# The inverse of a chunk's triangular matrix, level by level: products, copies and additions on 32 of 64 columns

**Profile.** How to read it: one execution, slowest core, us unless ns; L and a number is a source line. 1 busy time by engine, 2 the same in 40 slices (tenths; PEclk the granted TensorE clock), 3 DMA queues, 4 the chain that set the end, 5 groups by cost and what they waited for, 6 DMA issues and landing times.

```text
span 1082.4 us, 17414 instructions; the slowest of 8 cores (1069.1 to 1082.4 us)
## 1 busy us (share of the span) xinstructions
PE 1027.1 (95%) x7518; PEld 825.6 (76%) x7518; DVE 605.3 (56%) x665; ACT 518.6 (48%) x609; POOL 78.4 (7%) x90
## 2 busy tenths in 40 slices
PE   6999999999999989899999998789999999989997
PEld 5888888888888788677778776578877877767875
DVE  4332323232221475754553573289888889777885
ACT  5232323232211443553435253477777777866773
POOL 0000000000000220132212141000000000000000
PEclk9999999999999999989997999799999999999999
DMA  6323232323222244120111044469999999767993
GB/s 214 117 78 137 78 117 78 117 78 117 78 93 102 78 139 126 62 101 20 42 52 57 13 143 152 168 219 332 346 347 324 340 342 349 260 233 283 332 339 130
DMA packets 28091, 182.16 MB, mean 168 GB/s; under 512 B 4151, under 2 KB 4935, under 8 KB 6894
## 3 DMA queue, kind: packets, MB, share of 16 engines
q1 hardware_dynamic: 28014, 181.04, 48.6%
HBM read 179.17 MB, written 1.86 MB: 167 GB/s over the span
## 4 chain that ended last, share of the span: by engine, by line
PE 79%; DVE 8%; ACT 6%; issue 4%; DMA 3%; SPq 0%; ACTq 0%; DVEq 0%
PE ps L526 63%; DVE w_lo L495 4%; ACT w_hi L479 3%; PE ps L1832 2%; DMA raw<-in_panels 1%; DMA x<-in_panels 1%; PE ps L536 1%; PE ps L1814 1%; PE ps L781 1%; PE ps L1823 1%; PE ps L1462 1%; ACT junk L630 1%; PE ps L1422 1%; PE ps L2393 1%; PE ps L657 1%
## 5 line engine op out<-in xcount | busy, mean ns | idle before, releaser
L495 DVE TENSOR_TENSOR w_lo<-raw,w_hi 128x2048 fp32r<-128x2048 f32 (+1 forms) x95 | 199.0, 2106 | 135.1 <-ACT w_hi L479 135.0
L479 ACT ACTIVATE w_hi<-raw 128x2048 fp32r<-128x2048 f32 (+1 forms) x96 | 165.3, 1734 | 185.3 <-PE ps L526 183.2
L526 PE MATMUL ps<-act_hi,w_hi 128*128 128x512 f32 (+2 forms) x504 | 191.1, 379 | 5.8 <-DVE act_lo L671 4.1
L526 PE MATMUL ps<-act_lo,w_hi 128*128 128x512 f32 (+2 forms) x504 | 188.4, 374 | 0.0
L526 PE MATMUL ps<-act_hi,w_lo 128*128 128x512 f32 (+2 forms) x504 | 188.4, 374 | 0.0
L495 DVE TENSOR_TENSOR w_lo<-act_memory,w_hi 128x2048 fp32r<-128x2048 f32 x56 | 126.5, 2286 | 14.9 <-ACT w_hi L479 14.9
L526 PEld LDWEIGHTS ps<-act_hi,w_hi 128*128 128x128 f32 x504 | 96.9, 192 | 24.5 <-issue 7.5
L526 PE MATMUL ps<-w_hi,m_hi 128*128 128x512 f32 x272 | 110.2, 405 | 3.5 <-DVE w_lo L495 3.5
L526 PEld LDWEIGHTS ps<-act_hi,w_lo 128*128 128x128 f32 x504 | 96.9, 192 | 16.4
L526 PEld LDWEIGHTS ps<-act_lo,w_hi 128*128 128x128 f32 x504 | 97.0, 192 | 16.2 <-issue 0.5
L526 PE MATMUL ps<-w_lo,m_hi 128*128 128x512 f32 x272 | 107.1, 394 | 0.0
(11 more groups left out here) (342 smaller groups left out, 1514.9 us busy)
## 6 DMA issues: line engine op xcount, KB each, us to landing
raw<-in_panels SPq DMA_DIRECT2D x87, 1024.0 KB, 6.5
act_memory<-in_panels SPq DMA_DIRECT2D x56, 1024.0 KB, 10.2
x<-in_panels SPq DMA_DIRECT2D x18, 1024.0 KB, 10.0
x<-in_x SPq DMA_DIRECT2D x4, 512.0 KB, 8.5
k_cache<-in_k_cache SPq DMA_DIRECT2D x2, 1024.0 KB, 6.2
v_cache<-in_v_cache SPq DMA_DIRECT2D x2, 1024.0 KB, 8.2
consts<-in_consts SPq DMA_DIRECT2D x1, 928.0 KB, 7.4
g_post<-in_norm_g SPq DMA_DIRECT2D x1, 512.0 KB, 12.7
```

The source lines that it names most:

```text
L479: ins = act.activation(half_of(hi[hi_slot(i)][:, :], half), half_of(raw_slots[raw_slot(i)], half), ACT.Copy)
L495: ins = dve.tensor_tensor(half_of(lo[slot][:, :], half), half_of(raw_slots[raw_slot(i)], half), half_of(hi[slot][:, :], half).bitcast(F32) ...
L526: mm = pe.matmul(out, left[a], right[b], start=(first and n == 0), stop=(last and n == 2))
```

**Timings so far.**

- device time, median of 3: 1086.97 us (1086.85 to 1148.83)
- the profiled execution's own time: 1084.15 us
- its span, from first to last instruction: 1082.4 us (cores: 1069.1 to 1082.4)
- mean granted TensorE clock of that core: 0.975 of full speed
- TensorE busy: 1027.1 us, 95%
- VectorE busy: 605.3 us, 56%
- ScalarE busy: 518.6 us, 48%
- GpSimd busy: 78.4 us, 7%
- chain that ended last: PE 79%, DVE 8%, ACT 6%, issue 4%, DMA 3%

**Reference program.**

```python
def rwkv7_scan(s0, r, w, k, v, a_, b_):
    def step(s, inp):
        r_t, w_t, k_t, v_t, a_t, b_t = inp
        sa = jnp.einsum('bhij,bhj->bhi', s, a_t)
        s = s * w_t[:, :, None, :] + sa[..., :, None] * b_t[:, :, None, :] + v_t[..., :, None] * k_t[:, :, None, :]
        return s, jnp.einsum('bhij,bhj->bhi', s, r_t)
    xs = tuple(jnp.swapaxes(t, 0, 1) for t in (r, w, k, v, a_, b_))
    s_fin, ys = lax.scan(step, s0, xs)
    return s_fin, jnp.swapaxes(ys, 0, 1)
...
def even_mixer(h, w_in, ...):
    ...
    s_fin, y = rwkv7_scan(s0, r_h, rh(decay), k_mod, v_h, -kk, kk * rh(a))
    ...
    mixed = jnp.concatenate([o_fox.reshape(bsz, t_len, FOX_WIDTH), y.astype(h.dtype)], axis=-1)
    out = mixed @ w_out
```

**Modification.** Three products of each level take and give 32 columns in place of 64: the moving operand is read with a stride that picks the filled columns (runs of 2, 4, 8, 16 and 32 columns with equal gaps for levels 2 to 6), and the result lies densely in PSUM. The copy of ScalarE and both additions of VectorE go by the same 256 in place of 512 columns and write with the stride. The stationary operand keeps 64 columns. As `y1` is itself the stationary operand of `qn`, its unfilled columns must be zero: each level has a `y1` tile of its own, cleared once by GpSimd. Three of them are cleared before the mixer, two after the first `lt3`. To make room, the load of `states_in` is put after a product of the last tile's preparation and ahead of one weight panel, and the receptance uses a small buffer of its own.

```diff
     with ExitStack() as s:
-        states_in = sb("states_in", [P, NS, 256], F32, s)
+        y1_4, y1_2 = (sb(f"y1_{n}", [P, TOK], F32, s)[:, :] for n in (4, 2))
...
+    with ExitStack() as s:
+        y1_5, y1_6 = (sb(f"y1_{n}", [P, TOK], F32, s)[:, :] for n in (5, 6))
...
+        with ExitStack() as late:
+            prev_r = sb("prev_r", [P, 1 + P + AHEAD], F32, late)
...
+        with ExitStack() as late:
+            states_in = sb("states_in", [P, NS, 256], F32, late)
...
-    G, u_tok, q_inv, t_inv, y1, lt_even = (xflat[:, TOK * i:TOK * i + TOK] for i in range(6))
+    G, u_tok, q_inv, t_inv, y1_3, lt_even = (xflat[:, TOK * i:TOK * i + TOK] for i in range(6))
...
+    y1 = {2: y1_2, 3: y1_3, 4: y1_4, 5: y1_5, 6: y1_6}
...
+    def sp_states_in(sp):
+        sp.wait_ge(s_rwe, E["lora_wa", OWN])
+        sp.dma_start(states_in[:, :, :], io["states_in"]).then_inc(s_sin, 16)
...
+        for lv in (2, 3, 4):
+            if lv > 2:
+                pool.wait_ge(s_y1z, lv - 2)
+            pool.memset(y1[lv], 0.0).then_inc(s_y1z, 1)
+        pool.wait_ge(s_y1z, 3)
         pool_gain_rows(pool)
+
+    def pool_last_levels(pool):
+        for c in range(2):
+            pool.wait_ge(s_ev[c], 5)
+        pool.wait_ge(s_rwp, L["lt3", 0])
+        pool.memset(y1[5], 0.0).then_inc(s_y1z, 1)
+        pool.wait_ge(s_y1z, 4)
+        pool.memset(y1[6], 0.0).then_inc(s_y1z, 1)
+        pool.wait_ge(s_y1z, 5)
...
+    def filled(a, lv, bit):
+
+        w = 1 << (lv - 1)
+        return a.rearrange("p (n b w) -> p n b w", b=2, w=w)[:, :, bit, :]
+
+    def of_levels(a, lv):
+        return a.rearrange("p (n w) -> p n w", w=1 << (lv - 1))
+
+    HALF_HEAD = HEAD // 2
+
+    def half_part(n):
+        return slice(HALF_HEAD * n, HALF_HEAD * n + HALF_HEAD)
...
-                mm = pe.matmul(ps[part(c), h, part(j)], lt[rows, part(hh)], t_inv[rows, part(hh)], start=True, stop=True)
+                mm = pe.matmul(of_levels(ps[part(c), h, half_part(j)], lv), lt[rows, part(hh)],
+                               filled(t_inv[rows, part(hh)], lv, 0), start=True, stop=True)
         step(mm, f"y1{lv}", X)
...
-                mm = pe.matmul(ps[part(other(h, c)), 1 + h, part(4 + j)], q_inv[part(c), part(hh)],
-                               y1[part(c), part(hh)], start=True, stop=True)
+                mm = pe.matmul(of_levels(ps[part(other(h, c)), 1 + h, half_part(8 + j)], lv), q_inv[part(c), part(hh)],
+                               filled(y1[lv][part(c), part(hh)], lv, 0), start=True, stop=True)
         step(mm, f"tn{lv}", X)
...
-                mm = pe.matmul(ps[part(c), 3, part(hh)], y1[part(c), part(hh)], q_inv[part(c), part(hh)],
-                               start=True, stop=True)
+                mm = pe.matmul(of_levels(ps[part(c), 3, half_part(hh)], lv), y1[lv][part(c), part(hh)],
+                               filled(q_inv[part(c), part(hh)], lv, 1), start=True, stop=True)
         step(mm, f"qn{lv}", X)
...
-        step(act.activation(y1.rearrange("p (h c) -> p h c", h=2), ps[:, 0:2, 0:256], ACT.Copy), f"y1{lv}", X)
+        if X == 0:
+            act.wait_ge(s_y1z, lv - 1)
+        w = 1 << (lv - 1)
+        step(act.activation(y1[lv].rearrange("p (h n b w) -> p h n b w", h=2, b=2, w=w)[:, :, :, 0, :],
+                            ps[:, 0:2, 0:P].rearrange("p h (n w) -> p h n w", w=w), ACT.Copy), f"y1{lv}", X)
...
-        T = t_inv.rearrange("p (h c) -> p h c", h=2)
-        step(dve.tensor_tensor(T, T, ps[:, 1:3, 256:512], ALU.add), f"tn{lv}", X)
+        w = 1 << (lv - 1)
+        T = t_inv.rearrange("p (h n b w) -> p h n b w", h=2, b=2, w=w)[:, :, :, 0, :]
+        step(dve.tensor_tensor(T, T, ps[:, 1:3, 256:256 + P].rearrange("p h (n w) -> p h n w", w=w), ALU.add), f"tn{lv}", X)
...
-        step(dve.tensor_tensor(q_inv, q_inv, ps[:, 3, :], ALU.add), f"qn{lv}", X)
+        Q = filled(q_inv, lv, 1)
+        step(dve.tensor_tensor(Q, Q, of_levels(ps[:, 3, 0:256], lv), ALU.add), f"qn{lv}", X)
...
-                dve.wait_ge(s_late, LATE)
+                dve.wait_ge(s_sin, 16)
...
+                if X == 0 and lv == 3:
+                    pool_last_levels(pool)
...
-        sp_panels(sp, E0 + 4, EVEN_END + 2)
+        sp_panels(sp, E0 + 4, EVEN_END + 1)
+        sp_states_in(sp)
+        sp_panels(sp, EVEN_END + 1, EVEN_END + 2)
```

More of the change, by code:

```diff
@@ L112 @@
 POINTS = 16
+AHEAD = 2
 SCORES_AT = (24, 30, 40, 46)
@@ L397, in program @@
     s_mhi, s_mlo = sem("fox_hi_done"), sem("fox_lo_done")
+    s_y1z, s_sin = sem("y1_cleared"), sem("states_loaded")
     s_rwd, s_rwa, s_rwe, s_rwp = (sem(f"rwkv_{n}_steps") for n in ("dve", "act", "pe", "pool"))
@@ L966, in program @@
     Q_SCALE = -(HEAD ** -0.5)
-    AHEAD = 2
     BEFORE_OWN = OWN_AT - AHEAD
@@ L988, in sp_mixer_constants @@
         sp.dma_start(lora_g[:, :], io["rw_g2"][0]).then_inc(s_late, 16)
-        sp.dma_start(states_in[:, :, :], io["states_in"]).then_inc(s_late, 16)
         sp.dma_start(sel_streams, io["sel_streams"]).then_inc(s_late, 16)
         sp.dma_start(f_cache[:, :, :], io["f_cache"]).then_inc(s_late, 16)
-    NSMALL, RWC, LATE = 16 * 6, 16 * 2, 16 * 4
+    NSMALL, RWC, LATE = 16 * 6, 16 * 2, 16 * 3
+    def sp_states_in(sp):
+        sp.wait_ge(s_rwe, E["lora_wa", OWN])
+        sp.dma_start(states_in[:, :, :], io["states_in"]).then_inc(s_sin, 16)
     def sp_caches(sp, b):
@@ L1062, in dve_token_shift, with dve_shifted @@
             dve_shifted(dve, i, c, m, pr, OWN_AT, dst, pr, prev[c][:, 0:TOK])
-    def dve_shifted(dve, i, c, m, pr, at, dst, src, before):
-        starts = prev[c][:, at:at + P].rearrange("p (b r) -> p b r", b=NS)[:, :, 0]
+    def dve_shifted(dve, i, c, m, pr, at, dst, src, before, scaled=None):
+        scaled = prev[c] if scaled is None else scaled
+        starts = scaled[:, at:at + P].rearrange("p (b r) -> p b r", b=NS)[:, :, 0]
         dve.wait_ge(s_mx[c], m + 1)
@@ L1372, in act_receptance @@
         act.wait_ge(s_ev[0], 5 + i)
-        act.activation(prev[0][:, 1:1 + P + AHEAD], ps[:, 6, 0:P + AHEAD], ACT.Copy, scale=p_mu[:, i:i + 1])\
+        act.activation(prev_r[:, 1:1 + P + AHEAD], ps[:, 6, 0:P + AHEAD], ACT.Copy, scale=p_mu[:, i:i + 1])\
            .then_inc(s_mx[0], 1)
@@ L1377, in dve_receptance @@
         pr = ps[:, 6, 0:P + AHEAD]
-        dve_shifted(dve, i, 0, 5 + i, pr, AHEAD, r_own[:, i, :], pr[:, AHEAD:AHEAD + P], prev[0][:, AHEAD:AHEAD + P])
+        dve_shifted(dve, i, 0, 5 + i, pr, AHEAD, r_own[:, i, :], pr[:, AHEAD:AHEAD + P], prev_r[:, AHEAD:AHEAD + P], prev_r)
     def pe_values(pe, t, quarter):
```

**Outcome.** The kernel needs nearly the same time, 0.42% more.

| | before | after |
|---|---|---|
| device time, median of 11 runs each | 1086.85 us | 1089.86 us |
| ratio after / before | | 1.0042, 95% interval 1.0022 to 1.0063 |
| profiled execution, its own time | 1084.15 us | 1088.71 us |
| its span (all cores) | 1082.4 us (1069.1 to 1082.4) | 1086.9 us (1073.4 to 1086.9) |
| mean granted clock of the slowest core | 0.975 | 0.964 |

Ratios, intervals and averages over several runs go by the fast executions of each kernel, the medians of the table by all of them, so that their quotient is 1.0028.

The account below looks back on a forecast made before the run. TensorE was taken to bound the kernel between 450 and 662 us. Savings of 8.4 + 2 + 1.5 less 3 us gave about 9 us less, or 1078 us, with a range of 1072 to 1086 us.

Parts of the forecast that it names:

- The 8.4 us for qn: In the 20 qn products between 450 and 662 us: 32 columns bring each from 0.92 to about 0.50 us, saving 8.4 us.
- Where TensorE bounds the kernel: Between 450 and 662 us TensorE was taken as the bound, with the three kinds of product in the chain of waits.
- The 2 us for y1 and tn: In the 36 y1 and tn products: a shorter tail and a little pace save 0.05 us each, 2 us.
- The 1.5 us for copies and additions: VectorE's additions falling to about 0.42 us, ScalarE's copies to 0.38 us; 1.5 us counts where a tile's preparation waits for VectorE.
- The clearings of the y1 tiles and the late load of the states at nothing: Five clearings of 0.53 us on a GpSimd 7% busy, and a load in a queue that waits anyway: no cost.
- The 3 us against it: Set against the savings: some of TensorE's gain turns into waits for split weight panels, 3 us.
- The opposite case, 1090 us: Short-run reading or weight loads set the narrow matmuls' pace; no TensorE gain, new waits and late load cost; over-2%-slower chance 0.02.

**Why the prediction was wrong.**

I forecast 1078 us, about 9 us less than before, and the change took 1089.86 us. Two steps failed: the 8.4 us that the products qn were to save, which came out at nothing, and the clock of TensorE, which had no term in the sum and cost an estimated 6 us.

**The main cause.** The change is slower, 1.0042 of before (1.0022 to 1.0063), because its products stream half of their columns in the same time, and TensorE is then granted its lower clock, half rate, for longer around 560 to 720 us. With all 64 columns streamed again, read in the same order and with the changed copies and additions kept, the kernel took 0.9983 of before (0.9962 to 1.0003), while the change in the same job took 1.0056 (1.0037 to 1.0076). A core was on average at half rate (its half-rate time, 2 x (1 - mean granted clock) x span) for 46.8 us with all columns, 58.6 us with half of them, and 43.4 us in the kernel before. So 12 of the 15 us more go when the width alone is undone; by what the other 3 come isn't shown. A line through the spans and half-rate times of the cores has 0.39 us of span for each us at half rate. Fifteen us are then an estimate of about 6 us; what the change saves at equal clock, about 3 us by such lines for the two kernels, doesn't cover it. The spans of the cores grew by 2.6 us on average (1076.8 to 1079.4 us in that job), that of the slowest core, which is the metric, by 5.5 us (1082.8 to 1088.3 us): the cores don't lose the clock alike.

**Where TensorE bounds the kernel: right.** The products lay on the chain of waits that ended last, before and after, and TensorE had 79% of that chain before and 84% after.

**The 8.4 us for qn: the first step that failed.** I had read that weight loads follow each other at 28 ns on two quarters and at 14 ns on four, about 56 ns for a quarter either way, and concluded that a quarter's stream of 64 moving columns is the limit. It is one of two nearly equal limits. The stationary operand keeps 64 columns, and its load is as long as the stream. qn took 0.92 us before and after, its 32 loads 1.02 us both times. Blocks of small products run by themselves settled it: 64 instructions took 1.94 us on two quarters with 64, 32 or 16 moving columns, 1.82 us with only the stationary columns halved, and 1.09 us with both halved. The gain was 0 instead of 8.4 us. The Trainium skill, page "TensorE: Matmul & The Clock Gate", section "LDWEIGHTS (loading the stationary operand)", puts a load at its columns divided by 1.2 in ns, whatever the rows; for 64 columns that is an estimate of 53 ns, and the trace comes out a little above it, with 1.94 us for 64 loads over two quarters, or about 61 ns for one of a quarter.

**The 2 us for y1 and tn: right in kind, half in size.** I had given them 0.05 us each for a shorter tail and a little pace. They went from 0.62 to 0.60 us, and their weight loads kept their pace (0.56 us for 32 of tn). The starts of the 56 products before and after show about 0.03 us for a product of this sort, some 1 us in all.

**The 1.5 us for copies and additions: their sizes right, their worth small.** VectorE's additions took 0.42 us (0.69 before) and ScalarE's copies 0.39 us (0.60 before). With these and all columns streamed, two kernels measured 0.9995 (0.9972 to 1.0018) and 0.9983 (0.9962 to 1.0003), which is not clear of no gain.

**The clearings of the y1 tiles and the late load of the states at nothing: right.** With only these and the small buffer for the receptance, at full width, the kernel took 1.0006 of before (0.9985 to 1.0027). The clearings took 0.53 us each on an engine that waited anyway.

**The 3 us against it: the wrong cause, and the second step that failed.** I had put them down as waits for split weight panels. But TensorE waited 7.2 us in all for VectorE's part of the panels, before and after (slowest core of each). What came was the clock, which the prediction left out, though the trace of before showed 0.76 of full speed on average from 570 to 600 us and single falls behind 627 us on three of eight cores. After the change every core fell to half rate for 6.8 us between about 625 and 640 us, and the same unchanged block of eight matmuls took 1.97 us instead of 1.09 us.

**The opposite case, 1090 us: half right.** It named weight loads as the pace, and this is what happened. It put the loss on new waits and the late load; the waits for panels didn't grow, and the late load cost nothing that can be measured. That 1090 us is so near the measured time is luck.

**What stays open.** How the chip arrives at the lower clock isn't settled. On core 1 the clock falls at 633 us, behind some 20 us in which only two changed products lie (y1 at 612.6 us and qn at 617.1 us). With only qn narrow, 20 of 56 products, the half-rate time was already 58.2 us. With all products wide and only the clearings, buffers and late load of the change, six of eight profiled cores were at half rate between 600 and 645 us too, for 3.4 us each instead of 6.8 us. The number of streamed columns is shown as the cause by undoing it alone; the way from there to each single fall isn't shown.

**What to carry to other kernels.**

Before you narrow a small matmul, ask which of its two operands sets the pace: where its weight load is as long as its stream, as here, only halving both shortened it much, and the row to read is the series of weight loads, not the busy time of the matmuls. Ask also what the granted clock does in that stretch. Where a kernel stands near a fall to half rate, work that streams less in the same time may lose more by the clock than it saves, and undoing the width alone shows it.

**What the runs showed of the hardware.**

- fp32 products of 64 stationary columns on two diagonal quarters of the array kept one pace with 64, 32 and 16 moving columns: 1.94 us for 64 instructions. Going round all four quarters they ran in 1.02 us, and with 32 by 32 columns in 0.65 us, 10 ns for each.
- Reading all 64 columns of the moving operand by the change's order, in short runs with jumps, cost nothing here: tn and qn took 0.62 and 0.92 us, as in plain order.
- Two kernels with the same sequence of instructions and nearly the same pace of products (0.60 and 0.62 us for y1 and tn, 0.92 us for qn) differed by 12 us in half-rate time (46.8 and 58.6 us), with only the streamed columns and the place of qn's result in its bank between them. The Trainium skill, page "TensorE: Matmul & The Clock Gate", section "Part 1: The HAM clock gate (the "warmup" mystery)", tells of two levels between which a monitor of TensorE's activity switches; the traces agree, with granted clocks of 0.5 and 1.0 and nothing between in the records of the profiled executions.
